# Attention in one transformer-like layer: scores computed a second time as keys by queries, in place of transposed probabilities

## The chip, the cores and the metric

The kernel runs on one core of a Trainium2 chip. The metric is device time in microseconds: 2450.42 us, the median of three runs (2447.82 to 2452.09). Beside the runs there is one profiled execution, and all rows below come from it.

## The reference

One layer over 1024 latent tokens of width 1024, with 256 context tokens ahead of them: norm and modulation, one input projection, then two groups of channels: a long convolution (512 channels) and attention (8 query heads, 2 key heads, head size 64), an output projection, and a mixture of 16 experts. The change is inside the attention:

```python
def attend(q, k_all, v_all):
    s = jnp.einsum("bqgrd,bkgd->bgrqk", q, k_all, preferred_element_type=F32) * (HEAD_DIM ** -0.5)
    p = jax.nn.softmax(s, axis=-1).astype(v_all.dtype)
    return jnp.einsum("bgrqk,bkgd->bqgrd", p, v_all)
```

Each latent query attends over 1024 latent and 256 context keys: 1280 keys, ten key tiles of 128. The tests draw the norm gains large, so the scores are far from zero, and the maximum has to be taken out before the exponential.

## The kernel before

The kernel is written by hand for each engine, with semaphores for order. Its stages follow each other: filters and modulation, input projection, convolution by Fourier transforms, attention, output projection with the router, selection of tokens, experts. The experts take the larger part of the time (from about 940 us on); they are not touched.

**Numbers in two parts.** Products of high precision are made from a rounded high part and a low part (`_hi`, `_lo`, type fp32r). For queries and keys the two parts of 64 rows are stacked, so that one product over 128 rows contracts both parts of the query (`qT`) with `kT_hi` or `kT_lo`.

**Attention before** (the functions `attend` on TensorE, `soften` on ScalarE, `maxima` on VectorE, a loop at L786 to L790 on GpSimd). The work is cut into 4 pairs (a head of each key group), each with 16 steps: a step is a block of 128 queries of one head against all 1280 keys. Scores are queries by keys: a row of the PSUM tile is a query. In a step TensorE computes the scores (L1003, L1004; three parts of 512, 512 and 256 columns, two products each) into one of two sets of three banks; VectorE takes the negated maximum of each row (L1835); ScalarE takes the exponential with that maximum as bias, and its sum (L1397); VectorE inverts the sum (L1839, one element per row); GpSimd multiplies the probabilities by it (L789); TensorE transposes them four steps later (L1026) in thirds, and ScalarE (L1408) and VectorE (L1830) copy them to `probT`. After eight steps twenty value products (`values`, L1010) give 512 queries of two heads, which VectorE copies to `mix_at` (L1844). Queries for coming steps are split (L1377, L1791), transposed (L990) and copied (L1381) in between.

**Before and after it.** The inverse transform of the convolution runs over four groups of 128 channels (c = 0 to 3; L974 and L980 on TensorE, L1370 copies on ScalarE, L1806 to L1818 mixing on VectorE). The first exponential waits until the last group is mixed. Behind the attention, ScalarE and VectorE split the output weights `wo` (L1454, L1888), four of which are loaded early (L666) and four once `mix_at` is complete (L669).

Of the kernel before, what the change touches and what calls it, by code (L numbers as in the profile page):

```python
# [7 lines left out]
P = 128  # L8
# [34 lines left out]
def constants():  # L43
# [58 lines left out]
    for g in range(4):  # L102
        selr[32 * g:32 * g + NE] = np.eye(NE)
    return {
        "selr": np.ascontiguousarray(selr, f32),
        "sel": np.ascontiguousarray(sel, f32),
# [7 lines left out]
def build(nc, t, out):  # L114
# [228 lines left out]
    def over_channels(eng, split, work):  # L343
# [13 lines left out]
    qs = at("qs", [P, 2, TT, 2, HD], 56, fp32r)  # L357
    qT = at("qT", [P, 2, SEQ], 64, fp32r)
    prob = at("prob", [P, 4, KT * P], 159)
    probT = at("probT", [P, 2, KT, 512], 179)  # L360
    nmax = at("nmax", [P, 4], 219)
    psums = at("psums", [P, 4], 219.125)
    prcp = at("prcp", [P, 4], 219.25)
    names3 = """kshi_ok kslo_ok kT_ps kT_ok qshi_ok qslo_ok s_ps mx_ok p_ok rs_ok pn_ok t_ps te_ok td_ok
        pv_ps pve_ok at_free""".split()
    S.update({n: sem(n) for n in names3})
    STEPS = 16
    NPAIR = NQ // 2
    LAG = 4
    KROUND = [(w, kv, a) for w in (0, 1) for kv in range(NKV) for a in (0, 4, 8)]  # L370
    SET = 3 * 512
    TROUND = ((0, 4), (4, 8), (8, KT))
    V_SLOT = (LAG - 1, LAG + 7)
    V_BANK = 3 * (LAG % 2)

    QROUND = {3: (0, 1), 5: (1, 1), 12: (0, 0), 14: (1, 0)}  # L380

    def schedule(kind):


        rounds, k = [], -2 if kind == "tail" else 0
        for s in range(LAG if kind == "tail" else STEPS):
            now = []
            for j in range(3):
                if not (kind == "first" and s < LAG):
                    now.append((k, "p", j))  # L390
                k += 1
            if kind != "tail" and s in QROUND and not (kind == "last" and s > 8):
                now.append((k, "q") + QROUND[s])
                k += 1
            rounds.append(now)
        return rounds

    ROUNDS = {kind: schedule(kind) for kind in ("first", "mid", "last", "tail")}
    RB = ROUNDS["mid"][-1][-1][0] + 1
    BEFORE = {"mid": "mid", "last": "mid", "tail": "last"}  # L400

    def evacuations(kind):


        of, a, d = {}, (-2 if kind == "tail" else 0), 0
        for s, now in enumerate(ROUNDS[kind]):
            if kind == "first" and s < LAG:
                a, d = a + 2, d + 1
            for entry in now:
                if entry[1:] == ("p", 2):  # L410
                    d += 1
                    of[entry[0]] = ("td_ok", STEPS, d)
                else:
                    a += 1
                    of[entry[0]] = ("te_ok", RB - STEPS, a)
        return of

    EVACUATED = {kind: evacuations(kind) for kind in ROUNDS}

    def copied(eng, r, kind, k):  # L420

        if k in EVACUATED[kind]:
            name, per, count = EVACUATED[kind][k]
            eng.wait_ge(S[name], r * per + count)
        elif kind != "first":
            name, per, count = EVACUATED[BEFORE[kind]][k + RB]
            eng.wait_ge(S[name], r * per + (count - per))

    def thirds_done(kind, s):

        if s < 0:
            return thirds_done(BEFORE[kind], s + STEPS) - RB
        return [r[0] for r in ROUNDS[kind][s] if r[1] == "p"][-1]

    def over_pairs(eng, body):
        body(0, "first")
        with eng.Fori(1, NPAIR - 1) as r:
            body(r, "mid")
        body(NPAIR - 1, "last")
        body(NPAIR, "tail")  # L440
# [4 lines left out]
    wo = at("wo", [P, 4, DM], 139)  # L445
# [53 lines left out]
    w_in = wm_in + wh_in + kin_in + [sem(f"w_in{i}") for i in range(RW - 8)]  # L499
    w_base = [16 * MU // 3] * 3 + [16 * HC] * 3 + [16 * NCLS] * 2 + [0] * (RW - 8)  # L500
# [54 lines left out]
    def _(sp):  # L555
# [115 lines left out]
        sp.wait_ge(S["kT_ok"], len(KROUND))  # L671
        sp.wait_ge(S["z_ps"], HC)
        for k in range(4):
            load_wo(k)
# [4 lines left out]
        sp.wait_ge(S["pve_ok"], 2 * NPAIR)  # L679
# [43 lines left out]
    def _(pool):  # L723
# [61 lines left out]

        with pool.Fori(0, NPAIR * STEPS // 4) as g:  # L786
            for m in range(4):
                pool.wait_ge(S["rs_ok"], g * 4 + m + 1)
                pool.tensor_tensor(prob[:, m, :], prob[:, m, :], prcp[:, m:m + 1].to_broadcast([P, KT * P]),  # L789
                                   ALU.mult).then_inc(S["pn_ok"], 1)  # L790
# [22 lines left out]
    def _(pe):  # L813
# [150 lines left out]
        pe.wait_ge(S["inv_in"], 2 * 16)  # L964
        for c in range(HC):
# [10 lines left out]
            for k2 in (1, 2, 3):  # L976
                for m in range(4):
                    tile, w = 2 * k2 + m // 2, m % 2
                    inv, col = (inv_a, IV + m * 2 * N1) if k2 == 1 else (inv_b, ((k2 - 2) * 4 + m) * 2 * N1)
                    last = pe.matmul(zb[k2][:, :], yspec[:, tile, w, ch], inv[:, col:col + 512],  # L980
                                     start=(m == 0), stop=(m == 3))
# [3 lines left out]
        pe.wait_ge(S["z_ok"], HC)  # L985

        def q_round(r, hh, half, ps):
            pe.wait_ge(S["qslo_ok"], r * 2 + hh + 1)
            for j in range(4):
                last = pe.transpose(ps[:, j * P:(j + 1) * P],  # L990
                                    qs[:, hh, 4 * half + j, :, :].rearrange("p a b -> p (a b)").bitcast(fp32),
                                    ident[:, :])
            return last

        for hh in (0, 1):
            q_round(0, hh, 0, bank[6 + hh]).then_inc(S["kT_ps"], 1)
        pe.wait_ge(S["kT_ok"], len(KROUND) + 2)

        def scores(s, j, a, z):
            half, hh, qt = s // 8, s // 4 % 2, s % 4  # L1000
            ps = bank[3 * (s % 2) + j][:, 0:(z - a) * P]
            q = qT[:, hh, (4 * half + qt) * P:(4 * half + qt + 1) * P]
            pe.matmul(ps, q, kT_hi[:, hh, a * P:z * P], start=True, stop=False)  # L1003
            return pe.matmul(ps, q, kT_lo[:, hh, a * P:z * P], start=False, stop=True)  # L1004

        def values(r, s):

            for kt in range(KT):
                for hh in (0, 1):
                    last = pe.matmul(bank[V_BANK][hh * HD:(hh + 1) * HD, :], v_all[:, kt, hh * HD:(hh + 1) * HD],  # L1010
                                     probT[:, hh, kt, :], start=(kt == 0), stop=(kt == KT - 1))
            last.then_inc(S["pv_ps"], 1)

        def attend(r, kind):
            for s, rounds in enumerate(ROUNDS[kind]):
                def transposes(n):
                    if n >= len(rounds):
                        return
                    k, what = rounds[n][:2]
                    copied(pe, r, kind, k - 2)  # L1020
                    if what == "p":
                        b, (a, z) = (s - LAG) % STEPS, TROUND[n]
                        if n == 0:
                            pe.wait_ge(S["pn_ok"], r * STEPS + (s - LAG + 1))
# [531 lines left out]
    def _(v):  # L1556
# [238 lines left out]
        for c in range(HC):  # L1795
            if c == HC - 1:
                low_q(0)
# [232 lines left out]
```

## Time and profile before

| what | before |
|---|---|
| median of three runs | 2450.42 us |
| profiled execution: its time / its span | 2444.95 us / 2443.1 us |
| granted TensorE clock, mean | 0.977 |
| busy: TensorE / VectorE / ScalarE / GpSimd | 2300.2 / 1791.4 / 1502.7 / 327.3 us |
| attention, from the first score to the last write of mix_at | 503.0 to 766.65 us |

The span runs from the first to the last instruction. Busy time is summed over an engine's instructions; on TensorE a product's recorded duration includes its way through the array, so products overlap, and their pace is read from the distance of their starts. The granted clock is 1.0 at 2.4 GHz and 0.5 at 1.2 GHz.

### The profile page before, as it was taken

To read this page: it belongs to the slowest core of one execution; us is meant where nothing else is said; L and a number is where in the kernel's file an instruction comes from. 1 tells how busy PE (TensorE), PEld (TensorE's weight loads), DVE (VectorE), ACT (ScalarE), POOL (GpSimd) and SP (SyncE) were. 2 spreads that over 40 slices of the span, in tenths; PEclk is the share of its full clock that TensorE was granted. 3 is DMA by queue.
4 is the path that set the end of the run, shared out by engine and by line. 5 is a ranking of instruction groups with operands and counts; after the bars stand their busy time and mean duration, and the time that the engine had idled before them with its cause. 6 is when DMAs were issued, how large, how long until landed. Compare 5 with 4: busy or idle time off the path is not lost.

```text
span 2443.1 us, 28201 instructions
## 1 busy us (share of the span) xinstructions
PE 2300.2 (94%) x10814; PEld 1787.4 (73%) x10814; DVE 1791.4 (73%) x1545; ACT 1502.7 (62%) x1512; POOL 327.3 (13%) x205
## 2 busy tenths in 40 slices
PE   7998998979998957999999999999999999999998
PEld 4367884556665746888888888888888888888886
DVE  5256445365554458889889889898898898898895
ACT  2165210256664434768768768768778778777774
POOL 0037002146561000000000000000000000000000
PEclk9999999989999978999999999999999999999999
DMA  7864104010001356999999999999999999999994
GB/s 251 314 203 117 56 26 170 9 37 1 0 1 52 129 220 239 354 366 392 368 368 397 359 372 397 366 364 397 366 366 396 364 367 393 366 375 388 365 371 139
DMA packets 216954, 646.16 MB, mean 264 GB/s; under 512 B 17369, under 2 KB 46557, under 8 KB 216195
## 3 DMA queue, kind: packets, MB, share of 16 engines
q1 hardware_dynamic: 210058, 622.86, 68.6%
q0 software_dynamic: 5888, 20.97, 3.1%
q8 instruction: 79, 1.29, 0.2%
q10 hardware_dynamic: 888, 0.70, 0.1%
q14 instruction: 41, 0.33, 0.0%
HBM read 615.12 MB, written 20.97 MB: 260 GB/s over the span
## 4 chain that ended last, share of the span: by engine, by line
PE 66%; issue 14%; POOL 6%; DVE 5%; ACT 5%; POOLq 2%; DMA 1%; DVEq 0%; ACTq 0%; SPq 0%
PE psum L311 19%; PE psum L313 19%; PE psum L312 19%; POOL prob L789 5%; PE psum L225 3%; ACT hring L1487 2%; DVE lring L1954 1%; PE psum L1158 1%; ACT xf L1467 1%; PE psum L236 1%; DVE hidT_lo L1974 1%; POOL rtmp L758 1%; ACT hidT_hi L1499 1%; POOLq L751 1%; POOLq L760 1%
## 5 line engine op out<-in xcount | busy, mean ns | idle before, releaser
L1954 DVE TENSOR_TENSOR lring<-wring,hring 128x2048 fp32r<-128x2048 f32 (+1 forms) x544 | 1143.8, 2130 | 164.1 <-ACT hring L1487 162.3
L1487 ACT ACTIVATE hring<-wring 128x2048 fp32r<-128x2048 f32 (+1 forms) x544 | 967.9, 1792 | 320.9 <-PE psum L313 304.0
L311 PE MATMUL psum<-hring,xe_hi 128*128 128x512 f32 (+1 forms) x1408 | 548.0, 389 | 3.3 <-ACT xf L1467 3.3
L313 PE MATMUL psum<-hring,xe_lo 128*128 128x512 f32 (+1 forms) x1408 | 542.9, 386 | 0.0
L312 PE MATMUL psum<-lring,xe_hi 128*128 128x512 f32 (+1 forms) x1408 | 542.0, 385 | 0.0
L311 PEld LDWEIGHTS psum<-hring,xe_hi 128*128 128x128 f32 x1408 | 264.4, 188 | 55.3 <-issue 3.7
L313 PEld LDWEIGHTS psum<-hring,xe_lo 128*128 128x128 f32 x1408 | 264.2, 188 | 51.8
L312 PEld LDWEIGHTS psum<-lring,xe_hi 128*128 128x128 f32 x1408 | 264.5, 188 | 49.0
L311 PE MATMUL psum<-hring,hidT_hi 128*128 128x512 f32 x672 | 263.4, 392 | 5.3 <-DVE hidT_lo L1974 5.3
L313 PE MATMUL psum<-hring,hidT_lo 128*128 128x512 f32 x672 | 261.6, 389 | 0.0
L312 PE MATMUL psum<-lring,hidT_hi 128*128 128x512 f32 x672 | 261.5, 389 | 0.0
L808 POOL DMA_INDIRECT out<-yb,slot_i x16 | 52.1, 3258 | 1418.2 <-DVE yb L1984 1418.2
L789 POOL TENSOR_TENSOR prob<-prob,prcp 128x1280 f32<-128x1280 f32 x64 | 148.8, 2338 | 108.5 <-DVE prcp L1839 107.5
L311 PEld LDWEIGHTS psum<-hring,hidT_hi 128*128 128x128 f32 x672 | 126.1, 188 | 35.0 <-DVE hidT_lo L1974 9.3
L313 PEld LDWEIGHTS psum<-hring,hidT_lo 128*128 128x128 f32 x672 | 126.1, 188 | 26.5
L312 PEld LDWEIGHTS psum<-lring,hidT_hi 128*128 128x128 f32 x672 | 126.1, 188 | 25.7
L1408 ACT ACTIVATE probT<-psum 128x512 f32<-128x512 f32 x128 | 70.7, 595 | 79.3 <-PE psum L1026 79.3
L1026 PE MATMUL psum<-ident,prob 128*128 128x128 f32 x640 | 95.5, 277 | 16.0 <-DVE probT L1830 7.7
L1835 DVE TENSOR_REDUCE nmax<-psum 128x1 f32<-128x1280 f32 x64 | 95.3, 1490 | 20.6 <-PE psum L1004 20.5
L1026 PEld LDWEIGHTS psum<-ident,prob 128*128 128x128 f32 x640 | 72.7, 141 | 38.0 <-ACT probT L1408 15.0
L1003 PE MATMUL psum<-kT_hi,qT 128*128 128x512 f32 (+1 forms) x192 | 82.9, 432 | 5.8 <-ACT prob L1397 5.1
L1397 ACT ACTIVATE prob<-psum,nmax 128x1280 f32<-128x1280 f32 x64 | 85.2, 1331 | 1.0
(302 smaller groups left out, 2798.5 us busy)
## 6 DMA issues: line engine op xcount, KB each, us to landing
wring<-in_w_down SPq DMA_DIRECT2D x160, 1024.0 KB, 7.5
wring<-in_w_gate SPq DMA_DIRECT2D x128, 1024.0 KB, 9.1
wring<-in_w_up SPq DMA_DIRECT2D x128, 1024.0 KB, 9.0
wring<-in_w_gate SPq DMA_DIRECT2D x128, 352.0 KB, 4.0
wring<-in_w_up SPq DMA_DIRECT2D x128, 352.0 KB, 5.7
wmod<-in_w_mod SPq DMA_DIRECT2D x24, 1024.0 KB, 7.1
wring<-in_w_down SPq DMA_DIRECT2D x16, 512.0 KB, 7.8
wh<-in_w_in SPq DMA_DIRECT2D x12, 512.0 KB, 4.0
```

The source lines that it names most:

```text
L225: last = pe.matmul(psum[:, :], fm[:, j, c:c + P], src[:, w, j * HYW:(j + 1) * HYW], start=(n == 0), stop=(n == len(mm) - 1))
L311: pe.matmul(ps, hi, w_hi, start=first, stop=False)
L312: pe.matmul(ps, hi, w_lo, start=False, stop=False)
L313: return pe.matmul(ps, lo, w_hi, start=False, stop=last)
L789: pool.tensor_tensor(prob[:, m, :], prob[:, m, :], prcp[:, m:m + 1].to_broadcast([P, KT * P]), ALU.mult).then_inc(S["pn_ok"], 1)
L1003: pe.matmul(ps, q, kT_hi[:, hh, a * P:z * P], start=True, stop=False)
L1026: last = pe.transpose(bank[6 + k % 2][:, (kt - a) * P:(kt - a + 1) * P], prob[:, b % 4, kt * P:(kt + 1) * P], ident[:, :])
L1397: act.activation(prob[:, e % 4, :], psum[:, SET * (e % 2):SET * (e % 2) + KT * P], ACT.Exp, bias=nmax[:, e % 4:e % 4 + 1], accum_out=psums ...
L1408: last = act.activation(probT[:, b // 4 % 2, a:z, (b % 4) * P:(b % 4 + 1) * P], bank[6 + k % 2][:, 0:(z - a) * P].rearrange("p (a b) -> p ...
L1487: last = act.activation(hring[u % RH][:, 0:c], wring[u % RW][:, 0:c], ACT.Copy)
L1835: v.tensor_reduce(nmax[:, s % 4:s % 4 + 1], psum[:, SET * (s % 2):SET * (s % 2) + KT * P], AX.X, ALU.max, negate=True).then_inc(S["mx_ok"], 1)
L1954: last = v.tensor_tensor(l[:, 0:c], w[:, 0:c], hi[:, 0:c].bitcast(fp32), ALU.subtract)
```

## The change

The unit of work becomes half a pair: 512 queries of two heads (`hh` = 0, 1), so 8 units (`NU`), each with ten key tiles (`kt`). The loops are unrolled.

- **Scores for the maxima only.** `scores(u, s, first)` keeps queries by keys, with the product of `kT_hi` alone, and VectorE reduces it to `nmax` (`maximum`). In the loop there is one set of three banks for it, and `scores(u + 1, kt)` waits for maximum `kt - 1` of that unit.
- **Scores turned round.** `turned_scores(u, kt, hh)` computes keys by queries: 128 keys by 512 queries in one bank per head. Its second product has 68 rows: 64 of the low key part against the high query part, and 4 rows of ones in `kT_lo` against rows 64 to 67 of `qm`, which hold the negated maxima (`maxima_rows` on TensorE brings them into rows, `maximum_rows` on VectorE spreads them with the constant `blk`). So the maximum is already subtracted, and ScalarE's exponential writes `probT` directly, a ring of six tiles (`PR`).
- **Value products** (`values`) come after each odd key tile, two key tiles in a row, into banks 5 and 6 by turns.
- **Sums.** GpSimd adds the tiles of probabilities of a unit (18 additions of 128x512) into `acc`; two products with ones give the sums for all rows (`denominators`), issued at `kt == 3` of the next unit. VectorE inverts them and multiplies (`divide`): the position in its order is after `maximum(u + 1, 3)` and before `maximum(u + 1, 4)`.
- **Queries.** Four rounds of query transposes are put into the last channel group of the inverse transform; the others come at `kt == 5` for two units ahead.
- **Mixing of the last channel group** moves from before the attention into unit 0, in four stages between the maxima.
- **Moves.** `qs`, `qT`, `wo` and others get new places; `wo` is at 56 instead of 139; `blk` is loaded ahead of `wo`; the weight ring of the experts shares semaphores (`w_in`) with earlier loads.

Cut to its core, the diff:

```diff
+        def scores(u, s, first):
+            hh, qt = s // 4, s % 4
+            if s % 4 == 0:
+                pe.wait_ge(S["qT_ok"], 2 * u + hh + 1)
+            for ps, (a, z) in zip(range(first, first + 3), THIRDS):
+                last = pe.matmul(bank[ps][:, 0:(z - a) * P], qT[u % 3][:, hh, qt * P:(qt + 1) * P],
+                                 kT_hi[:, hh, a * P:z * P], start=True, stop=True)
+            last.then_inc(S["s_ps"], 1)
...
+        def turned_scores(u, kt, hh):
+            n = tile_of(u, kt, hh)
+            if kt == 0:
+                pe.wait_ge(S["nm_ok"], 2 * u + hh + 1)
+            need(pe, "ex_ok", n - 1)
+            ks = slice(kt * P, (kt + 1) * P)
+            pe.matmul(bank[3 + hh][:, :], kT_hi[:, hh, ks], qT[u % 3][:, hh, :], start=True, stop=False)
+            pe.matmul(bank[3 + hh][:, :], kT_lo[0:KROWS, hh, ks], qm[u % 3][0:KROWS, hh, :], start=False, stop=True
+                      ).then_inc(S["st_ps"], 1)
...
+        def denominators(u):
+            pe.wait_ge(S["sum_ok"], (u + 1) * (KT - 1))
...
+            for hh in (0, 1):
+                last = pe.matmul(bank[7][hh * HD:(hh + 1) * HD, :], ones[:, 0:HD], acc[:, u % 2, hh, :], start=True, stop=True)
+            last.then_inc(S["den_ps"], 1)
...
+        for s in range(8):
+            if s == 1:
+                pe.wait_ge(S["z_ok"], HC)
+            need(pe, "mx_ok", s - 1)
+            scores(0, s, 3 * (s % 2))
+            if s >= 1:
+                for _ in range(5):
+                    pe.matmul(bank[6][:, 0:P], ident[:, :], ident[:, :], start=True, stop=True)
+            if s == 5:
+                maxima_rows(0, 0)
+        maxima_rows(0, 1)
+        for u in range(NU):
+            ahead = u + 1 < NU
             for kt in range(KT):
                 for hh in (0, 1):
+                    turned_scores(u, kt, hh)
+                if ahead and kt < 8:
+                    pe.wait_ge(S["mx_ok"], 8 * (u + 1) + kt)
+                    scores(u + 1, kt, 0)
+                if kt % 2 == 0:
+                    continue
+                if kt > 1:
+                    values(u, kt - 3)
+                    values(u, kt - 2)
+                elif u > 0:
+                    values(u - 1, KT - 2)
+                    values(u - 1, KT - 1)
+                if kt == 3 and u > 0:
+                    denominators(u - 1)
+                if kt == 5 and u + 2 < NU:
+                    query_transposes(u + 2, 0, bank[5 + (u + 1) % 2])
+                    query_transposes(u + 2, 1, bank[7])
+                if kt == 7 and ahead:
+                    maxima_rows(u + 1, 0)
+                if kt == 9 and ahead:
+                    maxima_rows(u + 1, 1)
...
+        for u in range(NU):
+            if u >= 2:
+                pool.wait_ge(S["den_ps"], u - 1)
+            for kt in range(1, KT):
+                for hh in (0, 1):
+                    pool.wait_ge(S["ex_ok"], tile_of(u, kt, hh) + 1)
+                    total, now = acc[:, u % 2, hh, :], probT[:, (u * KT + kt) % PR, hh, :]
+                    so_far = probT[:, u * KT % PR, hh, :] if kt == 1 else total
+                    last = pool.tensor_tensor(total, so_far, now, ALU.add)
+                last.then_inc(S["sum_ok"], 1)
+                pool.drain()
...
+        def divide(u):
+            v.wait_ge(S["den_ps"], u + 1)
+            v.reciprocal(rden[:, :], bank[7][:, :])
             v.drain()
...
+            v.tensor_tensor(mix_at[:, u // 2, u % 2 * 512:(u % 2 + 1) * 512], bank[5 + u % 2][:, :], rden[:, :], ALU.mult
+                            ).then_inc(S["mix_ok"], 1)
             v.drain()
...
+        for u in range(NU):
+            for s in range(8):
+                if u + 1 < NU:
+                    maximum(u + 1, s, 0)
+                    if s in (4, 5):
+                        query_rows(u + 1, s - 4)
+                if u == 0 and s % 2 == 0:
+                    mix_channels(HC - 1, s // 2)
+                if u > 0 and s == 3:
+                    divide(u - 1)
+                if s == 7 and u + 1 < NU:
+                    maximum_rows(u + 1, 0)
+                    maximum_rows(u + 1, 1)
+            if u % 2 == 1 and u + 3 < NU:
+                low_q((u + 3) // 2)
+        divide(NU - 1)
```

## Rows read from the trace of the kernel before

**Rows 1.** Busy time by stretch; us busy (x instructions), granted clock, DMA.

```profile
core 0: us, PE busy (x) PEld busy (x) DVE busy (x) ACT busy (x) POOL busy (x), PEclk, DMA share, GB/s
503.00:767.00 264.00, 238.51 (x1400) 164.84 (x1400) 146.76 (x217) 164.76 (x278) 148.84 (x64) 0.97 0.02 5
599.00:602.00 3.00, 0.80 (x7) 0.56 (x5) 3.00 (x3) 1.60 (x3) 2.42 (x1) 1.00 0.00 0
602.00:606.00 4.00, 3.64 (x14) 2.99 (x16) 2.20 (x4) 1.91 (x3) 2.15 (x1) 0.57 0.00 0
```

**Rows 2.** Groups by line, 470 to 772 us; busy, mean ns, idle, releaser.

```profile
L789 POOL TENSOR_TENSOR prob<-prob,prcp 128x1280 f32<-128x1280 f32 x64 | 148.8, 2338 | 108.5 <-DVE prcp L1839 107.5
...
L1835 DVE TENSOR_REDUCE nmax<-psum 128x1 f32<-128x1280 f32 x64 | 95.3, 1490 | 20.6 <-PE psum L1004 20.5
L1397 ACT ACTIVATE prob<-psum,nmax 128x1280 f32<-128x1280 f32 x64 | 85.2, 1331 | 1.0
...
L1408 ACT ACTIVATE probT<-psum 128x512 f32<-128x512 f32 x128 | 70.7, 595 | 79.3 <-PE psum L1026 79.3
```

**Rows 3.** Timeline of a row block, 647 to 648 us; start, duration.

```profile
647.17 0.39 PE L1004 MATMUL psum<-kT_lo,qT 128*128 128x512 f32 x1
...
647.40 0.28 PE L1003 MATMUL psum<-kT_hi,qT 128*128 128x256 f32 x1
...
647.52 0.28 PE L1004 MATMUL psum<-kT_lo,qT 128*128 128x256 f32 x1
...
647.64 1.03 PE L1026 MATMUL psum<-ident,prob 128*128 128x128 f32 x8
647.84 1.49 DVE L1835 TENSOR_REDUCE nmax<-psum 128x1 f32<-128x1280 f32 x1 [0.27 <-PE psum L1004]
```

**Rows 4.** Timeline around one set of value products, 605 to 615 us.

```profile
605.62 0.35 PE L1004 MATMUL psum<-kT_lo,qT 128*128 128x256 f32 x1
...
605.90 8.80 PE L1010 MATMUL psum<-probT,v_all 128*64 128x512 f32 x40
...
614.64 1.09 PE L1026 MATMUL psum<-ident,prob 128*128 128x128 f32 x8
```

**Rows 5.** Timeline of the stage's end, 756 to 767 us.

```profile
756.54 0.42 DVE L1830 COPY probT<-psum 128x256 f32<-128x256 f32 x1 [1.85 <-PE psum L1026]
...
757.12 8.80 PE L1010 MATMUL psum<-probT,v_all 128*64 128x512 f32 x40 [0.61 <-DVE probT L1830]
...
765.96 0.69 DVE L1844 COPY mix_at<-psum 128x512 f32<-128x512 f32 x1 [8.99 <-PE psum L1010]
```

**Rows 6.** Timelines: identity products, last channels' copies and mixing, table load.

```profile
47.81 1.58 PE L829 MATMUL psum<-ident 128*128 128x128 f32 x12
496.93 2.06 ACT L1370 ACTIVATE zs<-psum 128x512 f32<-128x512 f32 x4 [9.96 <-PE psum L980]
...
500.75 2.09 DVE L1806 TENSOR_TENSOR ztmp<-zs 128x256 f32<-128x256 f32 x6
...
506.62 1.28 DVE L1818 SCALAR_TENSOR_TENSOR mix_hy<-ysum,invn,x_all 128x1024 f32<-128x1024 f32 x1
...
509.61 1.28 ACT L1397 ACT_TABLE_LOAD   x1 [6.66 <-DVE nmax L1835]
```

**Rows 7.** Groups by line on VectorE, reciprocals, 90 to 250 us.

```profile
L1695 DVE RECIPROCAL qst<-qst 128x11 f32<-128x11 f32 x7 | 1.6, 228 | 2.0 <-ACT qst L1320 2.0
...
L1615 DVE RECIPROCAL invn<-psum 128x4 f32<-128x4 f32 x1 | 0.2, 171 | 0.0
```

**Rows 8.** Timeline of the low parts of queries, alone and beside GpSimd.

```profile
499.54 1.29 DVE L1791 TENSOR_TENSOR qs<-qk_all,qs 128x512 fp32r<-128x512 f32 x2 [5.39 <-ACT qs L1377]
598.57 3.40 DVE L1791 TENSOR_TENSOR qs<-qk_all,qs 128x512 fp32r<-128x512 f32 x2
...
598.74 2.69 POOL L789 TENSOR_TENSOR prob<-prob,prcp 128x1280 f32<-128x1280 f32 x1 [0.97 <-DVE prcp L1839]
```

**Rows 9.** Groups by line on GpSimd, two-operand instructions of 512 columns.

```profile
L773 POOL TENSOR_TENSOR yspec<-prod 128x512 f32<-128x512 f32 x8 | 11.4, 1422 | 0.0
...
L728 POOL TENSOR_TENSOR fw3m<-fw 128x512 f32<-128x512 f32 x1 | 1.3, 1254 | 14.2 <-DMA fw<-in_filt_w 14.2
```

## What the change does to the time: the prediction

> **What bounds the kernel now.** I read the busy time by stretch first. The change touches the attention stage, 503 to 767 us, where TensorE is the busiest engine (238.5 us of 264, granted clock 0.97, so nearly all at 2.4 GHz) [rows 1]. Then the groups by line of that stage: a row block of 128 queries costs one maximum of 1490 ns, one exponential of 1331 ns, two copies of 595 ns and one normalisation of 2338 ns on GpSimd; 64 of each [rows 2]. No engine is full, but TensorE comes nearest: 264 us for 64 blocks is 4.1 us a block. The timeline then gives what I build on. TensorE issues a 512-column product of rounded operands every 0.23 us and a 256-column one every 0.12 us (647.17 to 647.40 to 647.52); from the end of that issue (647.64) to the maximum's start (647.84) is 0.20 us [rows 3]. A value product, both heads of one key tile, is four of the 40 records between 605.90 and 614.64, 0.87 us less a little for the switch at the end: 0.86 (its two halves of 64 columns run beside each other). Going from full products to these costs 0.16 us (605.62 + 0.12 to 605.90) [rows 4]; I take as much for the way back, an estimate. From VectorE's end to TensorE's start is 0.16 us (756.54 + 0.42 to 757.12) [rows 5].
>
> **What goes.** All transposes of probabilities, their copies on ScalarE and VectorE, the 64 normalisations on GpSimd, and the low-part product of the first scores. What comes is costed as a new stage, from the end of the inverse transform to the last write of mix_at (766.65 us now [rows 5]).
>
> **Prelude.** ScalarE starts copying the last channels at 496.93 [rows 6]; the 16 query transposes now before that add 2.0 us (8 take about 1.0 [rows 3]), so the copies end at 501.1. Eight blocks of scores (0.58 us: 0.23 + 0.23 + 0.12) follow, and from the second on five identity products each, whose 10 records take 1.3 us (12 in 1.58 [rows 6]); 0.1 for waits makes 2.0 a block, above the maximum's 1.49. Start of the last block 513.1, its end 513.7, maximum at 515.4, the row of maxima through TensorE and VectorE (0.16 + 0.2 + 0.2 + 0.69 + 0.16, taking its product as a 512-column PSUM read, 0.69 [rows 5]) 516.8, and 0.5 of the table load's 1.28 that stays uncovered [rows 6]: 517.3. Between 512 (VectorE sets the pace) and 520 (identity products at half clock).
>
> **A unit of the loop (units 1 to 6).** Scores of the next unit have one set of banks, so block k+1 waits for the maximum of block k. From an even block's end that is 0.20 + 1.49 + 0.16 = 1.85 us, of which two turned scores (four products, 0.92) are cover and 0.93 is stall. A pair of key tiles is then 0.58 + 1.85 + 0.58 + two value products with both switches (1.72 + 0.3 = 2.0) + 0.92 = 5.9 us; behind the odd block the value products hide the maximum. Four pairs: 23.7. The ninth and tenth tile have no scores between them: TensorE waits for the exponentials (0.60 for 512 columns, from the copy of that size): 0.46 + 0.2 + 0.6 + 0.16 = 1.42 against 0.92, and 0.14 more for the second, 0.64 of stall; with 0.92, 2.0 and 0.92 that is 4.5. Denominators 0.86, query transposes 1.0, two rows of maxima 0.4, and at the edge 0.6, as the second row comes 1.05 after its issue and only 0.46 covers it. That is 31.1 before the division.
>
> **The division.** It stands between maximum 4 and maximum 5, and has a reciprocal of 128x512 that before does not have. The rows for reciprocals are of 4 elements, 171 ns, and 11, 228 ns: 8.1 ns an element [rows 7], hence 4.3 us. From below it is bounded by the plain 0.69 of a 512-column copy [rows 5]. I take 4.3, since the slope is of the operation itself. From block 3's end: value products 2.0, denominators 0.86, 0.20, reciprocal 4.3, product 0.69 and two drains 0.2 make 8.25; maximum 9.74; the next odd block 9.9. Without it that block starts at 2.86 + 0.92 + 0.58 + 1.85 = 6.2. So 3.7 us of TensorE stall, a unit of 34.8, six of them 209. Queued behind the reciprocal are the maximum, by it the scores, and by TensorE's order everything else.
>
> **Two smaller terms.** The low parts of the queries follow units 1 and 3: 3.40 us on VectorE while GpSimd runs [rows 8] against 1.4 until the first maximum could start: 2.0 each, 4. After the stalls of some 4 us the clock may fall: now TensorE has a granted 0.57 from 602 to 606 behind a gap in which it was busy 0.8 of 3 us [rows 1]. Half speed for 3.4 us of work costs 1.7; I take 1.0 a unit, 6 (0 to 10). Units 1 to 6: 219.
>
> **Unit 0.** VectorE sets it: eight maxima 11.9, the last channels' mixing 7.2 (500.75 to 507.90 [rows 6]), four waits for scores of 0.85 (3.4), 2.6 of copies and rows: 25. But mixing reads two SBUF operands while GpSimd now adds: such a pair of instructions took 3.40 there against 1.29 alone [rows 8], 2.6 times; 7.2 becomes 18.9, unit 0 becomes 37 (25 to 48).
> The row shows the pair of low-part subtractions ending only after GpSimd's 2.69 us instruction had ended (598.74 + 2.69 = 601.43) [rows 8]. The Trainium skill (SBUF — State Buffer, "SBUF: two separate sides") says that VectorE with two SBUF inputs and GpSimd hold the shared ports by an exclusive lock for a whole instruction, and the loser blocks fully. By that rule each of the 16 short instructions and the long one can wait for a whole add, bounded by 18 adds of 1.25 us, 22.5 in place of my 11.7: unit 0 would be 48 and the forecast 11 us later; by the row's ratio it stays 37.
>
> **Last unit.** No maxima; GpSimd sets it. An add of 128x512 takes 1.25 (alone) to 1.42 us [rows 9]; two and a drain (0.15, an estimate) 2.65, nine times 23.9, after 3 us of start; in units 1 to 6 the same 24 hides below 34.8. Then 1.3 for the denominators, 4.3, 0.8: 33.2.
>
> **Sum.** 517.3 + 37 + 219 + 33.2 = 806.5 against 766.65: 40 us slower. What follows (output projection) starts by the same chain; the moved weight buffer and the shared semaphores cost nothing, as the first four loads still land long before their use. The small load of blk goes out first on SyncE's queue behind the inverse transform, and I hide it below the copies of the last channels. The profiled execution is 2444.95 us, so 2485; against the median 2450.4, 2490.
>
> **Rivals.**
> 1. VectorE stays hidden (faster). The waits for VectorE in a unit are 4 x 0.93, 3.7, 0.6 and the clock's 1.0: 9.0. If TensorE's own work (26) set every unit, six units give back 54, unit 0 another 11: 2490 − 65 = 2425. It decides once 40 of these 65 are gone, so two thirds of every stall. For it: TensorE is also now the busiest engine. Against: the order of waits forces maximum before scores, and the 1490 ns are measured. Chance 0.15, with part-way results up to 2445.
> 2. The reciprocal runs at plain speed (0.69): 3.6 less in seven places, and no clock loss: −31, 2459. Against it is the slope over 4 to 11 elements; for it only that no long one is shown. 0.12.
> 3. GpSimd becomes the bound: with adds of 1.42 and blocked ones, 4 us a tile makes 37 a unit and 12 more in the last; with unit 0 by the lock rule some +25, 2515. Its rows speak for 1.25 to 1.42, so 24 to 27 a unit. 0.10.
> 4. The half clock stays for most of the stage: at a mean grant of 0.75, 26 us of work a unit become 34, half of it inside stalls: +4 in seven units, 2518. The stage now falls only to 0.97 [rows 1]. 0.10.
> The forecast has 0.53.
>
> **How the numbers follow.** Forecast's own range: 512 to 520, unit 0 25 to 48, clock 0 to 10: 2472 to 2508. The asked range leaves out most of rival 1 and the upper ends of 3 and 4: 2440 to 2515. About 0.2% (5 us) is what can be told from no change. Faster: rival 1 and the lucky end of rival 2, 0.18. Same, 2445.5 to 2455.3: part of rival 2 and of rival 1, 0.07. Slower 0.75.
>
> **What would show it.** A reciprocal row of 128x512 near 4.3 us, and TensorE idle for about 4 us before the scores of block 5 in each of units 1 to 6; 64 maxima at 1.49 with the even blocks' wait of 0.9; unit 0's mixing stretched by GpSimd's adds; mix_at's last write near 806. It is wrong if the reciprocal is near 0.7 us, if the last write lies before 767, or if GpSimd's adds show idle time only between units.

## The result: slower by 1.3%, and the profile after

The changed kernel takes 2482.39 us (median of 4 runs, 2480.35 to 2483.89), the kernel before 2451.18 us in the same series: a ratio of 1.0128 with a 95% interval of 1.0113 to 1.0144, or 31 us more. The forecast was 2490, its range 2440 to 2515, its chance for slower 0.75. In the two profiles the spans are 2478.5 and 2443.1 us, and the last write of mix_at ends at 799.48 + 0.69 = 800.17 against 766.65 [rows 5], 33.5 us later. Behind that point the kernels take the same time within 2 us, so the attention stage holds the whole difference.

The groups by line of the changed kernel from 497 to 806 us (busy us, mean ns of one, idle time before and its releaser):

```profile
L732 POOL TENSOR_TENSOR acc<-acc,probT 128x512 f32<-128x512 f32 x128 | 162.4, 1290 | 83.6 <-ACT probT L1378 78.8 <-issue 4.8
L1795 DVE TENSOR_REDUCE nmax<-psum 128x1 f32<-128x1280 f32 x64 | 95.4, 1490 | 70.3 <-PE psum L953 63.2 <-DMA blk<-in_blk 6.1
L1378 ACT ACTIVATE probT<-psum 128x512 f32<-128x512 f32 x160 | 88.1, 598 | 190.3 <-PE psum L974 190.3
...
L953 PE MATMUL psum<-kT_hi,qT 128*128 128x512 f32 (+1 forms) x192 | 55.0, 397 | 43.6 <-DVE nmax L1795 42.1 <-ACT zs L1364 1.6
...
L1812 DVE RECIPROCAL rden<-psum 128x512 f32<-128x512 f32 x8 | 26.9, 3358 | 31.1 <-PE psum L994 31.1
```

Set against [rows 2], the 64 maxima cost what they did, the normalisations of 2338 ns are gone, and in their place stand 144 additions of 1.29 us and eight reciprocals of 3.36 us. The row to read is L953, the scores of the next unit: TensorE stood idle in front of them for 43.6 us, 42.1 of it waiting for a maximum.

The busy time by stretch (columns as in [rows 1]):

```profile
497.00:516.00 19.00, 16.84 (x107) 13.26 (x106) 13.82 (x13) 4.48 (x8) 0.31 (x1) 1.00 0.54 118
516.00:553.50 37.50, 27.67 (x107) 14.66 (x108) 30.22 (x31) 11.95 (x22) 23.02 (x17) 0.86 0.00 0
553.50:590.00 36.50, 30.93 (x124) 15.74 (x125) 19.90 (x16) 13.40 (x25) 23.75 (x20) 0.95 0.00 0
590.00:767.00 177.00, 148.13 (x588) 74.33 (x586) 96.81 (x73) 58.87 (x110) 110.94 (x90) 0.94 0.00 1
767.00:800.00 33.00, 25.66 (x100) 9.87 (x98) 8.62 (x5) 11.06 (x20) 24.91 (x20) 0.97 0.00 1
```

From 590 to 767 no engine is full: TensorE is busy 84%, GpSimd 63%, VectorE 55%. Before, TensorE was busy 90% of its stage [rows 1]. A kernel whose busiest engine has become less busy and which is still slower has an order of waits as its bound.

The timeline of a unit without low parts, at the two kinds of stall. First an ordinary pair of key tiles:

```profile
632.33 0.75 PE L953 MATMUL psum<-kT_hi,qT 128*128 128x512 f32 x3
...
634.66 0.86 PE L953 MATMUL psum<-kT_hi,qT 128*128 128x512 f32 x3 [0.67 <-DVE nmax L1795]
635.45 1.94 PE L984 MATMUL psum<-probT,v_all 128*64 128x512 f32 x8
...
633.11 1.49 DVE L1795 TENSOR_REDUCE nmax<-psum 128x1 f32<-128x1280 f32 x1 [2.09 <-PE psum L953]
635.55 1.49 DVE L1795 TENSOR_REDUCE nmax<-psum 128x1 f32<-128x1280 f32 x1 [0.95 <-PE psum L953]
```

The second scores wait 0.67 us for the maximum of the first, because the value products, which could cover it, come only behind the second. VectorE's two gaps are as uneven: 0.95 and 2.09 us. Then the division:

```profile
638.29 3.36 DVE L1812 RECIPROCAL rden<-psum 128x512 f32<-128x512 f32 x1 [1.25 <-PE psum L994]
641.72 0.69 DVE L1814 TENSOR_TENSOR mix_at<-psum,rden 128x512 f32<-128x512 f32 x1
642.51 1.49 DVE L1795 TENSOR_REDUCE nmax<-psum 128x1 f32<-128x1280 f32 x1
...
644.05 1.26 PE L953 MATMUL psum<-kT_hi,qT 128*128 128x512 f32 x3 [3.17 <-DVE nmax L1795]
645.24 3.14 PE L984 MATMUL psum<-probT,v_all 128*64 128x512 f32 x8
```

The wait is 3.17 us instead of 0.67, and what follows it runs slow: scores of 1.26 us and value products of 3.14 where the pair above has 0.86 and 1.94. In this stretch the granted clock is 0.50, so 1.2 GHz, for 3.4 us, from 644.2 to 647.7, and the two groups take 1.6 us more. Units 1 to 5 each have one such stretch at their block 5; unit 6 has 6.8 us of it, 23.9 us in all. (Blocks and units are counted from 0, so block 5 is `kt == 5`; in front of it stand the reciprocal and the fifth maximum.)

The second row of maxima ends the prelude and each unit, and so gives their lengths:

```profile
515.23 0.69 DVE L1806 TENSOR_TENSOR qm<-psum,blk 4x512 fp32r<-4x512 f32 x1 [0.47 <-PE psum L963]
...
553.50 0.69 DVE L1806 TENSOR_TENSOR qm<-psum,blk 4x512 fp32r<-4x512 f32 x1 [4.06 <-PE psum L963]
...
588.80 0.69 DVE L1806 TENSOR_TENSOR qm<-psum,blk 4x512 fp32r<-4x512 f32 x1 [4.05 <-PE psum L963]
...
624.99 0.69 DVE L1806 TENSOR_TENSOR qm<-psum,blk 4x512 fp32r<-4x512 f32 x1 [4.06 <-PE psum L963]
...
767.57 0.69 DVE L1806 TENSOR_TENSOR qm<-psum,blk 4x512 fp32r<-4x512 f32 x1 [4.06 <-PE psum L963]
...
799.48 0.69 DVE L1814 TENSOR_TENSOR mix_at<-psum,rden 128x512 f32<-128x512 f32 x1
```

Prelude to 515.92, unit 0 38.3 us, units 1 to 6 214.1 (35.3 to 36.2 each), last unit 31.9. In the experiments below, "a unit" is the mean of units 1 to 6 by these marks, 35.7 here; the starts differ by up to 3 us from profile to profile, so only differences of marks are compared.

### The profile page after: what moved, and what is told of

It is laid out like the page before. It is cut to its first block, busy times and chain, and to the rows that moved or that the text cites. A ratio compares the mean times of both kernels' runs of the same rounds, so it can differ in the third digit from the quotient of the medians.

```text
span 2478.5 us, 27105 instructions
## 1 busy us (share of the span) xinstructions
PE 2308.8 (93%) x10436; PEld 1750.3 (71%) x10436; DVE 1815.1 (73%) x1458; ACT 1437.1 (58%) x1416; POOL 361.2 (15%) x285
## 3 DMA queue, kind: packets, MB, share of 16 engines
q8 instruction: 79, 1.29, 0.2%
## 4 chain that ended last, share of the span: by engine, by line
PE 73%; DVE 9%; issue 6%; ACT 6%; DMA 2%; POOLq 2%; POOL 1%; DVEq 0%; ACTq 0%; SPq 0%
PE psum L312 19%; PE psum L314 18%; PE psum L313 18%; PE psum L226 3%; PE psum L984 3%; ACT hring L1453 2%; DVE nmax L1795 2%; PE psum L942 2%; PE psum L953 2%; DVE lring L1947 1%; PE psum L973 1%; DVE rden L1812 1%; PE psum L1137 1%; ACT xf L1433 1%; PE psum L237 1%
## 5 line engine op out<-in xcount | busy, mean ns | idle before, releaser
L1378 ACT ACTIVATE probT<-psum 128x512 f32<-128x512 f32 x160 | 88.1, 598 | 190.3 <-PE psum L974 190.3
L732 POOL TENSOR_TENSOR acc<-acc,probT 128x512 f32<-128x512 f32 x128 | 162.4, 1290 | 83.6 <-ACT probT L1378 78.8
L1795 DVE TENSOR_REDUCE nmax<-psum 128x1 f32<-128x1280 f32 x64 | 95.4, 1490 | 70.3 <-PE psum L953 63.2
L953 PE MATMUL psum<-kT_hi,qT 128*128 128x512 f32 (+1 forms) x192 | 55.0, 397 | 43.6 <-DVE nmax L1795 42.1
L984 PE MATMUL psum<-probT,v_all 128*64 128x512 f32 x320 | 85.0, 657 | 0.0
L953 PEld LDWEIGHTS psum<-kT_hi,qT 128*128 128x128 f32 x192 | 34.9, 198 | 63.6 <-DVE nmax L1795 55.7
L312 PE MATMUL psum<-hT_hi,wh_hi 128*128 128x512 f32 x192 | 75.8, 395 | 3.9 <-DVE wh_lo L1637 3.9
```

The source lines that it names most:

```text
L312: pe.matmul(ps, hi, w_hi, start=first, stop=False)
L732: last = pool.tensor_tensor(total, so_far, now, ALU.add)
L953: last = pe.matmul(bank[ps][:, 0:(z - a) * P], qT[u % 3][:, hh, qt * P:(qt + 1) * P], kT_hi[:, hh, a * P:z * P], start=True, stop=True)
L984: last = pe.matmul(bank[5 + u % 2][hh * HD:(hh + 1) * HD, :], v_all[:, kt, hh * HD:(hh + 1) * HD], probT[:, (u * KT + kt) % PR, hh, :], st ...
L1378: act.activation(probT[:, g % PR, hh, :], bank[3 + hh][:, :], ACT.Exp).then_inc(S["ex_ok"], 1)
L1795: v.tensor_reduce(nmax[:, u % 2, hh, qt:qt + 1], psum[:, first * 512:first * 512 + KT * P], AX.X, ALU.max, negate=True).then_inc(S["mx_ok" ...
```

## The experiments

All are edits of the changed kernel. The theory: the 31 us are waits of TensorE for VectorE, in two kinds (the reciprocal with its half clock, and two value products in a row), plus unit 0's mixing beside GpSimd.

**e1_no_inverse.** The reciprocals become copies, so that this kernel leaves the division out.

```
-            v.reciprocal(rden[:, :], bank[7][:, :])
+            v.tensor_copy(rden[:, :], bank[7][:, :])
```

> The changed kernel with the eight reciprocals of 128x512 replaced by plain copies of the sums (the division is left out, so the result is not the layer's). The copy should take 0.69 us where the reciprocal takes 3.36. Theory (the reciprocal is on TensorE's path between maximum 4 and maximum 5 in units 1 to 6, and in the last division): 7 x 2.67 = 18.7 us less, and 1.6 us a unit less for products that ran at half clock behind the stall, some 9: 2482 becomes 2454. Rival (the stall of 3.2 us in front of the scores of block 5 would stay, because those scores wait for something else): 2480 or more.

Measured 2458.02 us, 1.0026 of before (1.0017 to 1.0036). The reciprocal costs 24 of the 31 us. A unit is 31.4, and 31.2 where it has no low parts; the granted clock is 1.00 in units 1 to 6. The wait before block 5 is back at the ordinary value (here at 636.92):

```profile
636.92 0.86 PE L953 MATMUL psum<-kT_hi,qT 128*128 128x512 f32 x3 [0.66 <-DVE nmax L1795]
637.71 1.94 PE L984 MATMUL psum<-probT,v_all 128*64 128x512 f32 x8
```

So the division costs a unit 35.3 − 31.2 = 4.1 us: 3.17 − 0.66 = 2.5 of stall and 1.6 of clock.

**e2_one_value.** One value product behind each key tile instead of two behind each second one.

```
-                if kt % 2 == 0:
-                    continue
                 if kt > 1:
-                    values(u, kt - 3)
                     values(u, kt - 2)
                 elif u > 0:
-                    values(u - 1, KT - 2)
-                    values(u - 1, KT - 1)
+                    values(u - 1, KT - 2 + kt)
```

> The changed kernel with one value product after every key tile in place of two after every second. Theory (a pair of key tiles lasts 5.93 us because the even block's maximum, 1.85 us with its two hand-overs, is covered only by two turned scores of 0.94): now 0.94 + about 1.1 of a value product cover it each time, a pair takes 2 x (0.94 + 0.58 + 1.1) = 5.3 us, the wait for exponentials at the ninth and tenth tile goes too, and two more switches cost 0.3: about 2.5 us a unit, 18 us in all, 2464. Rival (a switch between full and 64-column products costs more than I read, 0.5 us and more each way): no gain or slower, 2482 to 2495.

Measured 2460.64 us, 1.0039 (1.0025 to 1.0053), 22 us below the changed kernel. A unit is 31.9. Each maximum now has a value product beside it, and the ordinary waits are gone. The division's wait is shorter as well, since the maximum behind it has one more product as cover:

```profile
636.57 0.84 PE L953 MATMUL psum<-kT_hi,qT 128*128 128x512 f32 x3 [1.94 <-DVE nmax L1791]
637.34 1.08 PE L984 MATMUL psum<-probT,v_all 128*64 128x512 f32 x4
...
731.86 1.43 PE L953 MATMUL psum<-kT_hi,qT 128*128 128x512 f32 x3 [1.94 <-DVE nmax L1791]
733.22 1.95 PE L984 MATMUL psum<-probT,v_all 128*64 128x512 f32 x4
```

Behind the same 1.94 us of idle the products keep full speed in units 1, 3 and 4, as at 636.57, and meet the lower clock in units 2, 5 and 6, as at 731.86. In units 1 to 6 the granted clock is 0.50 for 10.2 us in all, against 23.9 in the changed kernel. The gain of the order is therefore partly the clock's.

**e3_fill_stall.** Ten products of the identity with zeros, added into the open sums of the value products, stand in front of block 5's wait; they change no value.

```
+                    if kt == 5 and u > 0:
+                        pe.wait_ge(S["wr_z"], 1)
+                        for _ in range(10):
+                            pe.matmul(bank[5 + u % 2][:, 0:P], ident[:, :], w_r[:, :, 16:32], start=False, stop=False)
                     pe.wait_ge(S["mx_ok"], 8 * (u + 1) + kt)
```

> The changed kernel with ten products of the identity by zeros (20 records of 0.13 us, 2.6 us, added to the value sums of the unit, which they leave as they are) in the stall ahead of the scores of block 5 in units 1 to 6. Theory (the idle of 3.2 us there is what lets the clock fall, and the scores and value products behind it run at half speed: 1.26 and 3.07 us where 0.84 and 1.87 are usual): the clock stays, 1.2 to 1.6 us a unit, 7 to 10 us less, 2474. Rival (the fall has another cause, or zeros do not count as work): no change, 2482.

Measured 2475.87 us, 1.0098 (1.0081 to 1.0116), 6.5 below the changed kernel, for work that computes nothing.

```profile
641.80 2.40 PE L1019 MATMUL psum<-w_r,ident 128*128 128x128 f32 x20
645.12 0.84 PE L953 MATMUL psum<-kT_hi,qT 128*128 128x512 f32 x3 [0.93 <-DVE nmax L1799]
645.90 1.94 PE L984 MATMUL psum<-probT,v_all 128*64 128x512 f32 x8
```

The maximum still comes as late, but scores and value products take 0.84 and 1.94 again. Units 1 to 5 are 1.5 to 1.7 us shorter (33.7 and 34.6 against 35.3 and 36.2) and unit 6, with its longer stretch of half clock, is 2.8 shorter: 10.8 in six, in which the clock now never falls. Unit 0 was 1.9 longer in this profile (granted clock 0.82 there against 0.86), which no edit explains.

**e4_unit0_no_adds.** 16 of GpSimd's 18 additions of unit 0 are left out.

```
+                if u == 0 and kt < KT - 1:
+                    pool.wait_ge(S["ex_ok"], tile_of(u, kt, 1) + 1)
+                    pool.sem_inc(S["sum_ok"], 1)
+                    continue
```

> The changed kernel without 16 of the 18 additions of unit 0 on GpSimd (the sums of that unit are left out, so its part of the result is not the layer's). Theory (in unit 0 the mixing of the last channels takes 16 us and not 7.2 since each of its instructions waits for GpSimd's addition to end): the first stage falls from 6.19 to 2.1 us, the second from 4.3 to 2.2, the third by 1, unit 0 from 38 to about 30, so 7 to 8 us less: 2474. Rival (VectorE's instructions are slowed by something else, such as the exponentials' writes): no change.

Measured 2478.74 us, 1.0111 (1.0094 to 1.0128): 3.7 below the changed kernel, less than the theory's 8. The first stage of the mixing, in the changed kernel and then here:

```profile
518.75 6.19 DVE L1770 TENSOR_TENSOR ztmp<-zs 128x256 f32<-128x256 f32 x6
...
538.82 1.49 DVE L1777 TENSOR_TENSOR ysum<-ysum,ztmp 128x256 f32<-128x256 f32 x1
540.24 0.41 DVE L1778 TENSOR_TENSOR ysum<-ysum,ztmp 128x256 f32<-128x256 f32 x1
```

```profile
518.84 2.09 DVE L1778 TENSOR_TENSOR ztmp<-zs 128x256 f32<-128x256 f32 x6
...
547.59 0.69 DVE L1814 TENSOR_TENSOR qm<-psum,blk 4x512 fp32r<-4x512 f32 x1 [4.07 <-PE psum L971]
...
584.21 0.69 DVE L1814 TENSOR_TENSOR qm<-psum,blk 4x512 fp32r<-4x512 f32 x1 [4.07 <-PE psum L971]
```

Without GpSimd the same six instructions take 2.09 us, not 6.19, and unit 0 is 32.3 instead of 38.3. Of these 6.0 us, units 1 to 6 give 2.9 back: unit 1 takes 36.6 instead of 35.3, unit 2 37.9 instead of 36.2. The granted clock from 553.5 to 590 is 0.91 against 0.95: units 1 and 2 have 6.8 us each at 0.50, the changed kernel 3.4 each. By e3 such a stretch of 3.4 us costs 1.6, so two more cover the 2.9. Why the clock falls more there was not tested.

**e5_pieces.** On e2: the reciprocal in four pieces of 128 columns, one behind each of the maxima `s` = 3 to 6; the query transposes move to `kt == 8`, into the banks of scores, the first row of maxima to `kt == 8`, and the second, at `kt == 9`, ahead of the value product. VectorE's casts of the query rows (`query_rows`) move behind the first two maxima.

```
+        def invert(u, n):
             v.wait_ge(S["den_ps"], u + 1)
-            v.reciprocal(rden[:, :], bank[7][:, :])
+            v.reciprocal(rden[:, n * P:(n + 1) * P], bank[7][:, n * P:(n + 1) * P])
...
-                if u > 0 and s == 3:
+                if u > 0 and 3 <= s < 7:
+                    invert(u - 1, s - 3)
+                if u > 0 and s == 7:
                     divide(u - 1)
```

> One value product per key tile (2460.6 when alone), and the reciprocal cut into four of 128 columns, one behind each of the maxima 4 to 7 where VectorE is idle for 1.1 us a block, the multiplication behind maximum 8; the query transposes go to key tile 9 and to the scores' banks, the rows of maxima to tiles 9 and 10, to leave the sums' bank alone. Theory (the stall of 1.94 us ahead of the scores of block 5 and the half clock behind it are all that the reciprocal costs): 3 us a unit in six units, 2442. Rival (a reciprocal in pieces costs more in all, or its pieces delay each maximum behind them by a few tenths): 2450 to 2462.

Measured 2443.33 us, 0.9964 of before (0.9950 to 0.9978): faster than before. VectorE's timeline in one unit:

```profile
656.88 0.95 DVE L1805 RECIPROCAL rden<-psum 128x128 f32<-128x128 f32 x1
658.21 1.49 DVE L1788 TENSOR_REDUCE nmax<-psum 128x1 f32<-128x1280 f32 x1 [0.38 <-PE psum L952]
659.62 0.95 DVE L1805 RECIPROCAL rden<-psum 128x128 f32<-128x128 f32 x1
660.94 1.49 DVE L1788 TENSOR_REDUCE nmax<-psum 128x1 f32<-128x1280 f32 x1 [0.37 <-PE psum L952]
```

Each piece lies in a gap in which VectorE would wait for scores, and 0.37 of the gap is left. In units 1 to 6 no wait of TensorE for a maximum is left in the trace. A unit is 28.6 us, all of it TensorE's. This nearly closes the account of the changed kernel: its units 1 to 6 took 214.1, these 171.7, and the 42.4 between them are, within 0.9, the 32.5 us in which its TensorE waited for maxima (24 waits) and the 10.8 of half clock (e3). Smaller terms, more switches between kinds of product against shorter waits at the units' edges, were not told apart.

**e6_all.** On e5: the mixing cut into six parts over units 0, 1, 3 and 5, the low parts behind the maxima `s` = 1 and 2 of units 2 and 4, and in the last unit the last two tiles summed by TensorE.

```
+        PARTS = [(0, 0), (0, 1), (1, 0), (1, 1), (2, None), (3, None)]
+        SLOTS = [(0, 2), (0, 4), (0, 6), (1, 2), (3, 2), (5, 2)]
...
+                if (u, s) in SLOTS:
+                    mix_channels(HC - 1, *PARTS[SLOTS.index((u, s))])
+                if u in (2, 4) and s in (1, 2):
+                    low_half(u // 2 + 1, s - 1)
...
+            own = [] if u < NU - 1 else [KT - 2, KT - 1]
```

> e5 and three more: the mixing of the last channels in six parts, three in unit 0 and one each in units 1, 3 and 5; the low parts of the queries one head at a time behind maxima 2 and 3; in the last unit TensorE adds the sums of the last two key tiles itself, so that GpSimd ends two tiles earlier. Theory (unit 0 waits for mixing that waits for GpSimd; the low parts delay a unit's first maximum by 2 us; GpSimd sets the last unit): 8 to 10, 3 and 3 us less than e5: 2428, faster than the kernel before. Rival (the parts wait for GpSimd's additions wherever they stand, and delay those units as much): about 2438.

Measured 2431.29 us, 0.9918 of before (0.9901 to 0.9935): 19 us faster than before in its own series, 51 below the changed kernel. Unit 0 is 27.9 us, at a granted clock of 1.00 from 516 to 590. Against e5 unit 0 is 10.8 shorter, units 1 to 6 together are 1.5 longer, and the last unit is 2.6 shorter. The 3 us above the expectation lie partly in unit 3, of 30.4, where a mixing part waits for GpSimd's additions:

```profile
612.53 1.49 DVE L1781 SCALAR_TENSOR_TENSOR ysum<-ztmp,ysum 128x256 f32<-128x256 f32 x1
613.94 1.50 DVE L1782 SCALAR_TENSOR_TENSOR ysum<-ztmp,ysum 128x256 f32<-128x256 f32 x1
615.51 1.49 DVE L1797 TENSOR_REDUCE nmax<-psum 128x1 f32<-128x1280 f32 x1
```

Instructions of 0.41 us take 1.5, and the maximum behind them is late.

**e7_mix_first.** The last channels' mixing goes back ahead of the attention; all else as in the changed kernel.

```
-        for c in range(HC - 1):
+        for c in range(HC):
...
-                if u == 0 and s % 2 == 0:
-                    mix_channels(HC - 1, s // 2)
```

> The changed kernel with the mixing of the last channels back ahead of the attention, where GpSimd is idle. Theory (there it takes 7.2 us, in unit 0 16 us): the first maxima start 6 to 7 us later, unit 0 is about 11 us shorter (27): 2478. Rival (what unit 0 loses is in the clock and the hand-overs, not in mixing): 2484 to 2489.

Measured 2483.89 us, 1.0137 (1.0121 to 1.0154). The forecast of 2478 missed; the time is at the edge of the rival's 2484 to 2489. The first maximum started 8.2 us later (501.12 in the changed kernel):

```profile
501.96 2.10 DVE L1770 TENSOR_TENSOR ztmp<-zs 128x256 f32<-128x256 f32 x6 [6.62 <-ACT zs L1364]
...
507.83 1.28 DVE L1782 SCALAR_TENSOR_TENSOR mix_hy<-ysum,invn,x_all 128x1024 f32<-128x1024 f32 x1
509.28 2.89 DVE L1795 TENSOR_REDUCE nmax<-psum 128x1 f32<-128x1280 f32 x2 [0.16 <-issue]
```

The prelude ended at 525.3 instead of 515.9, with a granted clock of 0.82 to 516 instead of 1.00, and unit 0 took 29.2 instead of 38.3: 9.4 lost, 9.0 won. The rival is right in part: the clock stays at 1.00 in this unit 0, where the changed kernel has 10.2 us at 0.50. How much of the 9.0 is the clock's was not tested. Mixing inside unit 0 is neither better nor worse than ahead of it; what goes with a shorter unit 0 is to spread it, as in e6.

**e8_two_pieces.** e5 with the value products two in a row again.

```
+                if kt % 2 == 1:
+                    for back in (3, 2):
+                        if kt > 1:
+                            values(u, kt - back)
+                        elif u > 0:
+                            values(u - 1, KT + 1 - back)
-                if kt > 1:
-                    values(u, kt - 2)
-                elif u > 0:
-                    values(u - 1, KT - 2 + kt)
```

> e5 with the two value products in a row again: of e5's parts only the reciprocal in four pieces (0.95 us each, behind maxima 4 to 7) and the earlier rows of maxima and later query transposes stay. If the two repairs add (theory): the division's stall (3.17 us a unit in the changed kernel) and the half clock behind it (1.6) go from each of units 1 to 6, and the rows of maxima give 0.5 a unit more, while the even blocks keep their 0.65 of stall four times a unit; 2482.4 less 6 x 4.5 = 27 is 2455, between 2452 and 2460. Rival: with two products in a row the idle time of VectorE is uneven (0.94 behind an even maximum, 2.09 behind an odd one), so that a piece of 0.95 behind an even one pushes the next maximum by 0.2 each time and the pieces help less: 2461 to 2468. If it comes below 2447, the order of the value products was never worth anything once the reciprocal is cut, and e2 gained only by shortening the division's stall.

Measured 2454.63 us, 1.0015 (1.0005 to 1.0025). A unit is 30.5; from 553 to 767 us the granted clock is 1.00.

```profile
636.64 0.75 PE L952 MATMUL psum<-kT_hi,qT 128*128 128x512 f32 x3
...
638.97 0.86 PE L952 MATMUL psum<-kT_hi,qT 128*128 128x512 f32 x3 [0.66 <-DVE nmax L1790]
639.76 1.94 PE L981 MATMUL psum<-probT,v_all 128*64 128x512 f32 x8
```

The pieces, with the moves that came with them in e5, remove the long stall and the half clock without the better order; the ordinary wait of 0.66 in each pair stays. Put together, in us:

| | reciprocal whole | as a copy | in four pieces, transposes and rows of maxima moved |
|---|---|---|---|
| value products two in a row | 2482.4 | 2458.0 | 2454.6 |
| one behind each tile | 2460.6 | not run | 2443.3 |

The order of the value products is worth 22 us beside the whole reciprocal and 11 beside the cut one. The traces show the other 11 to be no third effect, but the part of the division's stall, and of the clock, that the better order happened to cover: the stall in front of block 5 falls from 3.17 to 1.94 us, 7.4 in six units, and the 13.7 us less of half clock are four stretches at about 1.6 each, 6.4. Of these 13.8 some 3.6 go off, since the ordinary waits that the order removes are 12.6 us beside the whole reciprocal and 16.2 beside the cut one; the 10 left are the other 11 within 1.

## Why the prediction was right, and which of its steps were off

It was right in sign and mechanism, and 8 us high in size. Its sum for the stage's end was 806.5, the trace has 800.17; term by term, predicted and measured:

| term | predicted | measured |
|---|---|---|
| prelude ends | 517.3 | 515.9 |
| unit 0 | 37 | 38.3 |
| units 1 to 6 | 219 | 214.1 |
| last unit | 33.2 | 31.9 |

- **What bounds it.** Held. TensorE waits for maxima where the prediction has it wait; the even blocks' wait is 0.66 us, not 0.93, and the one at block 5 3.17, not about 4. e1, which takes the reciprocal away, has the 31.1 us unit of the working as 31.2; a pair of key tiles takes 6.0 in e8 (630.63 to 636.64) against 5.9.
- **The reciprocal, mis-sized.** 4.3 us was taken from a slope over rows of 4 and 11 elements [rows 7]; it measures 3.36, and 0.95 for 128 columns, so 6.3 ns an element over 384 more, not 8.1. The division's net stall was put at 3.7 and is 2.5: 0.9 of the difference is the reciprocal's.
- **The clock, mis-sized the other way.** 1.0 a unit was forecast, 1.6 is measured, and 2.8 in unit 6 (e3, and e1's remainder). The division as a whole, 4.7 forecast, is 4.1.
- **Low parts.** 2.0 each forecast, 0.9 measured (36.2 against 35.3).
- **Unit 0: the sum right, its parts not.** The mixing was to stretch from 7.2 to 18.9; it took 6.19 + 4.25 + 2.50 + 1.26 = 14.2, twice its time alone. What made up for it is work that the step left out: it summed VectorE alone, and VectorE is done at 549.4, while TensorE still has the last two key tiles to do until the second row of maxima at 553.5 (idle 4.06 in its row). These 4 us, and 1.3 of low parts at the start, cancel the error, which is luck. The working has no term for the clock here, and TensorE ran at a granted 0.50 from 521.4 to 531.7.
- **Rival by the lock rule.** Unit 0 at 48 fell. The trace does show VectorE instructions held for most of an addition (1.49 in place of 0.41 at 538.82), but the next ones at 540.24 and after run free, so that about six additions' time is lost, not eighteen. The Trainium skill (SBUF — State Buffer, "SBUF: two separate sides") has the pair of ports held by whoever starts first, for a whole instruction; single rows, such as the 1.49, agree with it. What failed was the step from that rule to a wait for every instruction.
- **Last unit.** GpSimd sets it as forecast: pairs of additions of 2.50 with 0.16 between, 2.66 a tile against 2.65. Of the 1.3 us less, 0.9 is the reciprocal's.
- **The load of blk was not hidden** as the working had it: VectorE's first maximum waited for it (6.1 us idle in the row of L1795). The rows show no cost on TensorE: its second block of scores started at 501.71, behind the last copies of the channels (1.57 us of waiting for them), and the maximum had started at 501.12. The later blocks came every 1.69 us, not 2.0, and the prelude ended early.
- **The rivals.** "VectorE stays hidden" (2425, chance 0.15) was false of this kernel, and close to what its stage can do once the order is mended: e6 reaches 2431. TensorE's own work in a unit was put at 26 (its terms give 35.8 − 9.0 = 26.8); a unit of e5, with no such wait, is 28.6. "Reciprocal at plain speed" was put at 2459; e1, which makes it so, measured 2458. The drop was put at 31 and is 24, so that the two times meet is chance in part: the forecast stood 8 too high. The half clock did not last (granted 0.94 from 590 to 767), and GpSimd bound only the last unit.
- **The range.** The forecast's own range starts at 2472. Its lower terms (prelude 512, unit 0 25, clock 0) take 5.3 + 12 + 6 off 2490, which is 2467: the prelude's 5.3 is left out.

## What to carry to other kernels

Where an engine is busy 55% and still sets the pace, look at how its long instruction lies against the gaps that the other engine leaves it: cut to the size of the gap (0.95 us pieces of a 3.36 us reciprocal) and placed one to a gap, it cost TensorE no wait here (e5), though its total grew from 3.36 to 3.8 us. Work of the waiting engine that depends on nothing recent, here the value products, belongs one piece into each wait, not all of it behind every second one. And a repair that is measured alone can be credited with another's gain: run the two by two table before adding up.

## What the runs showed of the hardware

- A reciprocal of 128x512 from PSUM takes 3358 ns and one of 128x128 950, where a two-operand product of 128x512 takes 690.
- Behind 3.17 us of idle TensorE's granted clock was 0.50 in all six units of the changed kernel, for 3.4 us in five and 6.8 in one. Behind 1.94 us (e2) it was so in three of six, for 3.4 us each. Behind 0.93 us that followed 2.4 us of products with zeros (e3), and behind 0.66 (e1), in none. A stretch of 3.4 us cost 1.6. Useless work in a wait gained 6.5 us of the run.
- The cast of one row of queries, 64x512 with a single input, is 0.41 us alone (507.39) but 1.14 at 643.91 and 1.42 at 542.79, beside GpSimd's additions; in unit 0 of e4, which leaves these out, both casts take 0.41. So it is not only instructions with two inputs in SBUF that meet them. The Trainium skill (VectorE: DVE Perf Modes, "Mode 2×_2P — use both read ports for one tensor") has copies from SBUF to SBUF read one tensor through both ports; these rows agree.
- Value products two in a row cost 1.87 us (629.42 to 631.29), single ones 1.01 each (643.17 to 644.18 in e5): a switch to the tiles of 64 columns and back costs 0.15 us by these rows (2 × 1.01 − 1.87) and is cheap beside any wait that it covers.
